# Expert blocks in the order of the experts, with unused slots out of bounds in the gather and in an indirect store by pair

**Trace summary.** How to read it: one execution, slowest core, us unless ns; L and a number is a source line. 1 busy time by engine, 2 the same in 40 slices (tenths; PEclk the granted TensorE clock), 3 DMA queues, 4 the chain that set the end, 5 groups by cost and what they waited for, 6 DMA issues and landing times. The chain is left out here.

```text
span 3290.7 us, 41076 instructions
## 1 busy us (share of the span) xinstructions
PE 3042.1 (92%) x14800; PEld 2248.1 (68%) x14800; DVE 1593.9 (48%) x2030; ACT 1186.7 (36%) x1709; POOL 1168.4 (36%) x597
## 2 busy tenths in 40 slices
PE   8999999989999989999899998999995999999992
PEld 5666666448888878874487557998644777777772
DVE  4444444431111121447545454445337777777774
ACT  3333233111111112321233222333214777777773
POOL 1100010113434334430033224224002777777774
PEclk9999999999999999999899999999997999999996
DMA  2000001211111132257310014000215999999995
GB/s 98 22 25 20 20 26 42 112 46 49 40 51 51 51 114 92 94 198 250 117 51 7 33 47 166 14 14 32 114 62 202 368 370 366 372 370 373 370 363 210
DMA packets 116005, 445.93 MB, mean 136 GB/s; under 512 B 14626, under 2 KB 15586, under 8 KB 111026
## 3 DMA queue, kind: packets, MB, share of 16 engines
q1 hardware_dynamic: 102452, 392.61, 32.4%
q0 software_dynamic: 7984, 28.66, 2.6%
q10 hardware_dynamic: 5456, 23.10, 1.7%
HBM read 400.13 MB, written 44.10 MB: 135 GB/s over the span
## 5 line engine op out<-in xcount | busy, mean ns | idle before, releaser
L3053 DVE TENSOR_TENSOR moe_w_low<-moe_raw_up,moe_w_high 128x1024 fp32r<-128x1024 f32 x288 | 438.5, 1562 | 153.2 <-ACT moe_w_high L2993 153.2
L2916 POOL TENSOR_TENSOR moe_w_low<-moe_raw_down,moe_w_high 128x1024 fp32r<-128x1024 f32 x144 | 419.5, 2944 | 143.3 <-ACT moe_w_high L3003 143.3
L2993 ACT ACTIVATE moe_w_high<-moe_raw_up 128x1024 fp32r<-128x1024 f32 x288 | 305.1, 1062 | 188.1 <-PE ps L2956 111.5
L91 PE MATMUL ps<-x1T_high,w_up_high 128*128 128x512 f32 x704 | 274.7, 390 | 3.5 <-PEq L3276 3.5
L91 PE MATMUL ps<-x1T_low,w_up_high 128*128 128x512 f32 x704 | 274.4, 390 | 0.0
L91 PE MATMUL ps<-x1T_high,w_up_low 128*128 128x512 f32 x704 | 274.3, 390 | 0.0
L2971 PE MATMUL ps<-moe_w_high,moe_x_high 128*128 128x512 f32 x576 | 228.5, 397 | 4.0 <-DVE moe_x_low L3084 4.0
L2973 PE MATMUL ps<-moe_w_high,moe_x_low 128*128 128x512 f32 x576 | 225.5, 391 | 0.0
L2972 PE MATMUL ps<-moe_w_low,moe_x_high 128*128 128x512 f32 x576 | 225.4, 391 | 0.0
L801 POOL TENSOR_TENSOR w_up_high<-w_up,consts 128x1024 fp32r<-128x1024 f32 x44 | 83.6, 1900 | 382.7 <-PE ps L91 285.2
L279 POOL TENSOR_TENSOR qkv_low<-qkv_raw,qkv_high 128x1024 fp32r<-128x1024 f32 x22 | 53.6, 2436 | 437.5 <-ACT qkv_high L578 437.5
(11 more groups left out here) (468 smaller groups left out, 6562.9 us busy)
## 6 DMA issues: line engine op xcount, KB each, us to landing
moe_raw_up<-in_w SPq DMA_DIRECT2D x288, 512.0 KB, 9.3
moe_raw_down<-in_w SPq DMA_DIRECT2D x144, 512.0 KB, 9.9
w_ada<-in_w_ada SPq DMA_DIRECT2D x48, 512.0 KB, 4.9
w_up<-in_ffn_w_up SPq DMA_DIRECT2D x22, 1024.0 KB, 4.8
w_down<-in_ffn_w_down SPq DMA_DIRECT2D x44, 512.0 KB, 3.4
y_rows<-xT ACTq DMA_DIRECT2D x36, 512.0 KB, 8.3
qkv_raw<-in_attn_w SPq DMA_DIRECT2D x22, 512.0 KB, 3.5
y_rows<-zero_rows SPq DMA_DIRECT2D x1, 8192.0 KB, 29.1
```

Of the source, the lines that this page charges most:

```text
L91: ins = pe.matmul(out, stationary, moving, start=start and n == 0, stop=stop and n == last)
L2916: pool.tensor_tensor(w_low[:, down_slot(k)], raw_down[:, k], w_high[:, down_slot(k)].bitcast(F32), ALU.subtract).then_inc(down_low, 1)
L2993: act.activation(w_high[:, up_slot(n)], raw_up[:, n], ACT.Copy).then_inc(up_high, 1)
L3053: dve.tensor_tensor(w_low[:, up_slot(n)], raw_up[:, n], w_high[:, up_slot(n)].bitcast(F32), ALU.subtract).then_inc(up_low, 1)
```

**Old kernel.**

| | before |
|---|---|
| median of three runs | 3301.88 us (3294.61 to 3303.17) |
| span of the profiled execution | 3290.7 us |
| TensorE busy | 3042.1 us (92%) |
| VectorE busy | 1593.9 us (48%) |
| ScalarE busy | 1186.7 us (36%) |
| GpSimd busy | 1168.4 us (36%) |
| DMA traffic | 445.93 MB, mean 136 GB/s |
| mean granted clock of TensorE | 0.976 |

**Computes.**

```python
def hierarchical_moe(h, w_group, b_group, w_expert, b_expert, w1, w3, w2):
    group_probs = softmax(xf @ w_group + b_group)
    p_group, g_idx = top_k(group_probs, 1)
    e_logits = take_along_axis((xf @ w_expert + b_expert).reshape(n, 4, 8), g_idx, 1)
    p_exp, e_local = top_k(softmax(e_logits), 2)
    gate = p_group * p_exp / sum(p_exp)
    flat_e = (g_idx * 8 + e_local).reshape(-1)
    order = argsort(flat_e); tok = order // 2
    xs = xf[tok]                                       # 2048 rows of 1024
    hid = silu(ragged_dot(xs, w1, sizes)) * ragged_dot(xs, w3, sizes)   # 512 wide
    ys = ragged_dot(hid, w2, sizes) * gate[order]
    return segment_sum(ys, tok, num_segments=n)

x = x + gate2 * hierarchical_moe(h2, ...)
return rmsnorm(x, final_norm_w)
```

**Patch.** Blocks now follow each other in the order of the experts (each expert has at least one block, as before, and every block loads its weights, as before). Each slot holds the number of its pair (choice x 1024 + token), and unused slots hold a number beyond the bound. The gather of rows skips those; the store becomes an indirect DMA by pair that GpSimd issues in place of ScalarE. VectorE copies the two index columns, and GpSimd's gather stands between the second and the third of its four down pieces. The last stage loads rows in plain order from SyncE. A fill of 8 MB with zeros, in an earlier stage, is gone.

```diff
@@ stage_delta
-            sp.wait_ge(zeroed, 1)
-            sp.dma_start(d["y_rows"][SLOTS_MIN:, :].rearrange("(b p) n -> p b n", p=P),
-                         zeros[:].unsqueeze(1).to_broadcast([P, tail // P, D])).then_inc(filled, 16)
...
@@ stage_route
-            then(dve.scalar_tensor_tensor(second_on[:], start, EXPERTS - 1.0, experts, ALU.add, ALU.subtract))
...
-            then(dve.tensor_tensor(base[:], base[:], row(experts, EXPERTS), ALU.add))
-            then(dve.scalar_tensor_tensor(place[:], base[:], float(P), place[:], ALU.mult, ALU.add))
+            then(dve.scalar_tensor_tensor(place[:], row(start, EXPERTS), float(P), place[:], ALU.mult, ALU.add))
...
+            then(dve.tensor_scalar(pair[:], ps[:, 3, 0:BLOCKS], UNUSED, None, ALU.add))
+            dve.tensor_copy(m.slot_pair[:], pair[:])
+            then(dve.tensor_scalar(turned_pair[:], pair[:], float(T), -float(T), ALU.is_ge, ALU.mult))
+            then(dve.tensor_tensor(pair[:], pair[:], turned_pair[:], ALU.add))
+            then(dve.tensor_copy(m.slot_token[:, 0:BLOCKS], pair[:]))
+            dve.tensor_copy(m.slot_token[:, BLOCKS:], pair[:, 0:2])
@@ stage_experts, gpsimd
-            def gather(b, s, nth):
-                pool.tensor_copy(index[s][:], m.slot_token[:, ds(b, 1)]).then_inc(indexed[s], 1)
-                pool.wait_ge(indexed[s], nth)
-                pool.tensor_tensor(spare[:], m.ident[:, 0:1], m.ident[:, 1:2], ALU.add)
+            def gather(s):
                 pool.indirect_dma_start(x[s], None, d["h2_rows"],
                                         bass.IndirectOffsetOnAxis(ap=index[s][:], axis=0)
-                                        ).then_inc(gathered[s], 16)
+                                        bounds_check=T - 1, oob_is_err=False).then_inc(gathered[s], 16)
+            def scatter(o):
+                pool.indirect_dma_start(d["y_pairs"], bass.IndirectOffsetOnAxis(ap=row_index[o][:], axis=0),
+                                        y[o], None, bounds_check=TOP * T - 1, oob_is_err=False
+                                        ).then_inc(stored[o], 16)
...
             def step(i, s, before):
                 b = 2 * i + s
-                pool.wait_ge(x_turned, b + 1)
-                gather(b + 2, s, i + 2)
                 if before:
-                    lower_down(b - 1)
+                    lower_down(b - 1, 0)
+                    pool.wait_ge(x_turned, b + 1)
+                    pool.wait_ge(indexed[s], i + 2)
+                    lower_down(b - 1, 1)
...
+                gather(s)
+                if before:
+                    lower_down(b - 1, 2)
+                if before > 1:
+                    pool.wait_ge(y_out, NH * (b - 1))
+                    pool.wait_ge(row_indexed[s], i)
+                if before:
+                    lower_down(b - 1, 3)
+                if before > 1:
+                    scatter(s)
@@ stage_experts, scalar
-            def store(b, o):
-                act.wait_ge(y_out, NH * b + NH)
-                act.dma_start(d["y_rows"][ds(b * P, P), :], y[o]).then_inc(stored[o], 16)
...
-                if before > 1:
-                    store(b - 2, s)
@@ stage_experts, vector
+            def next_index(b, s):
+                dve.tensor_copy(index[s][:], m.slot_token[:, ds(b, 1)]).then_inc(indexed[s], 1)
+
             def copy_out(b, o, nth):
                 dve.wait_ge(stored[o], 16 * nth + 16)
+                dve.tensor_copy(row_index[o][:], m.slot_pair[:, ds(b, 1)]).then_inc(row_indexed[o], 1)
@@ stage_final
-        @block.gpsimd
-        def _(pool):
...
-                    pool.indirect_dma_start(y[j][s][:], None, d["y_rows"],
-                                            bass.IndirectOffsetOnAxis(ap=m.slot[:, j, t:t + 1], axis=0)
-                                            ).then_inc(gathered[s], 16)
+            def load(t):
+                s = t % DEEP
+                if t >= DEEP:
+                    sp.wait_ge(added, t - DEEP + 1)
+                for j in range(TOP):
+                    row = j * T + t * P
+                    sp.dma_start(y[j][s][:], d["y_pairs"][row:row + P, :]).then_inc(gathered[s], 16)
```

More of the change, by code:

```diff
@@ L61 @@
 BLOCKS += BLOCKS % 2
-SLOTS = BLOCKS * P
 SLOTS_MIN = EXPERTS * P
+UNUSED = 4096.0
 HT = DE // P
@@ L1944, in stage_delta @@
         state = sb("dn_state", [P, MW])
-        zeros = sb("zero_rows", [P, D])
         junk = sb("head_square", [P, MH, MHD])
         wg = sb("w_gates", [P, 2, DT, GATE_COLS])
-        zeroed, filled = sem("rows_zeroed"), sem("rows_filled")
         more = sb("dn_more", [P, 4, MW])
@@ L2000, in _ @@
             sp.dma_start(m.dn_norm_w[:], d["dn_norm_w"].partition_broadcast(P)).then_inc(w_loaded, 16)
-            tail = SLOTS - SLOTS_MIN
-            sp.wait_ge(zeroed, 1)
-            sp.dma_start(d["y_rows"][SLOTS_MIN:, :].rearrange("(b p) n -> p b n", p=P),
-                         zeros[:].unsqueeze(1).to_broadcast([P, tail // P, D])).then_inc(filled, 16)
             for q in range(2, GATE_CHUNKS):
@@ L2008, in _ @@
                 sp.dma_start(wg[:, q % 2], d["w_gates"][q]).then_inc(wg_loaded[q % 2], 16)
-            sp.wait_ge(filled, 16)
             for s in range(2):
@@ L2077, in _ @@
             dve.memset(state[:], 0.0).then_inc(state_done, 1)
-            dve.memset(zeros[:], 0.0).then_inc(zeroed, 1)
             dve.wait_ge(loaded, 16)
@@ L2614, in stage_route @@
         slot_f = sb("slot_f", [P, TOP, TT])
-        before_end = sb("before_end", [P, BLOCKS - EXPERTS, EXPERTS])
+        before_end = sb("before_end", [P, BLOCKS, EXPERTS])
         owner = sb("owner_f", [P, BLOCKS])
-        base = sb("place_base", [P, TT, EXPERTS])
-        second_on = sb("second_on", [P, EXPERTS])
+        pair = sb("pair_f", [P, BLOCKS])
+        turned_pair = sb("pair_second", [P, BLOCKS])
         slot_block = sb("slot_block", [P, TOP, TT])
@@ L2740, in _ @@
                 then(dve.tensor_tensor(carry[:, t + 1, :], carry[:, t, :], total[:, t, :], ALU.add))
-            then(dve.tensor_scalar(blocks[:], carry[:, TT, :], 1.0 / P, (P - 1.0) / P - 1.5 + 0.5 / P,
+            then(dve.tensor_scalar(blocks[:], carry[:, TT, :], 1.0 / P, (P - 1.0) / P - 0.5 + 0.5 / P,
                                    ALU.mult, ALU.add))
             then(dve.tensor_scalar(blocks[:], blocks[:], ROUND, ROUND, ALU.add, ALU.subtract))
-            then(dve.tensor_scalar(blocks[:], blocks[:], 0.0, None, ALU.max))
+            then(dve.tensor_scalar(blocks[:], blocks[:], 1.0, None, ALU.max))
             then(dve.tensor_copy(ends[:, 0, :], blocks[:]))
@@ L2753, in _ @@
             then(dve.tensor_tensor(start, end, blocks[:], ALU.subtract))
-            experts = iota[:, 0:EXPERTS]
-            then(dve.scalar_tensor_tensor(second_on[:], start, EXPERTS - 1.0, experts, ALU.add, ALU.subtract))
             then(dve.tensor_tensor(place[:], ps[:, 1, 0:TT * EXPERTS].rearrange("p (t e) -> p t e", e=EXPERTS),
                                    carry[:, 0:TT, :], ALU.add))
-            then(dve.tensor_scalar(base[:], place[:], (P - 1.0) / 2, 1.0 / P, ALU.subtract, ALU.mult))
-            then(dve.tensor_scalar(base[:], base[:], ROUND, ROUND, ALU.add, ALU.subtract))
-            then(dve.scalar_tensor_tensor(base[:], base[:], 1.0, row(second_on[:], EXPERTS), ALU.min, ALU.mult))
-            then(dve.tensor_tensor(base[:], base[:], row(experts, EXPERTS), ALU.add))
-            then(dve.scalar_tensor_tensor(place[:], base[:], float(P), place[:], ALU.mult, ALU.add))
+            then(dve.scalar_tensor_tensor(place[:], row(start, EXPERTS), float(P), place[:], ALU.mult, ALU.add))
             for j in range(TOP):
@@ L2773, in _ @@
                                        ALU.is_equal))
-                dve.tensor_tensor(at_block[:, j], at_block[:, j], along(ids[:], BLOCKS), ALU.mult
+                dve.tensor_tensor(at_block[:, j], at_block[:, j], along(ids[:, j], BLOCKS), ALU.mult
                                   ).then_inc(blocks_marked, 1)
@@ L2777, in _ @@
                                   ).then_inc(rows_marked, 1)
[L2779 to L2784, removed]
+            then(dve.tensor_tensor(before_end[:], end.unsqueeze(1).to_broadcast([P, BLOCKS, EXPERTS]),
+                                   iota[:, 0:BLOCKS].unsqueeze(2).to_broadcast([P, BLOCKS, EXPERTS]), ALU.is_le))
+            then(dve.tensor_reduce(owner[:], before_end[:], AX_X, ALU.add))
             then(dve.tensor_scalar(owner[:], owner[:], EXPERTS - 1.0, None, ALU.min))
             dve.tensor_copy(m.owner[:], owner[:])
-            then(dve.tensor_scalar(blocks[:], end, 0.5, 0.25 - 1.0 + EXPERTS / 2, ALU.mult, ALU.add))
+            then(dve.tensor_scalar(blocks[:], end, 0.5, 0.25 - 1.0, ALU.mult, ALU.add))
             then(dve.tensor_scalar(blocks[:], blocks[:], ROUND, ROUND, ALU.add, ALU.subtract))
             dve.tensor_copy(m.last_pair[:], blocks[:, EXPERTS - 1:EXPERTS])
-            dve.memset(m.slot_token[:, BLOCKS:], 0.0)
             dve.wait_ge(tabled, 1)
```

(81 more changed lines are left out.)

**After the run.** New time over old: 1.0121, so slower.

The changed kernel takes 3337.99 us (median of four, 3336.08 to 3342.41) against 3300.89 us for the kernel before (median of four, one run more than in the table above). The ratio on record is 1.0121, with a 95% interval of 1.0106 to 1.0135 (the two medians alone give 1.0112): slower by 37 us by the medians.

What follows compares the result with a forecast made beforehand. A loop through ScalarE, GpSimd's four down pieces and TensorE's release of ring slots was taken to bound the expert stage. 3302 + 45 (34 steady blocks) - 5 (last stage) gave about 3340 us, range 3270 to 3375.

Steps and rivals of the forecast that it cites:

- A block is a loop over GpSimd's four pieces and back over TensorE and ScalarE, and the gather will lie inside it: Expert stage: four GpSimd pieces (11.79 us), then TensorE frees ring slots, releasing ScalarE; net about 1.3 us more per block.
- The gather adds its 1.8 us and 0.2 us of issue to the loop: Expert stage, between GpSimd's second and third down piece: the gather adds 1.79 us and some 0.2 us of issue per block.
- ScalarE loses its wait for the result, 0.6 us won: Expert stage: ScalarE's 0.89 us wait goes, the next slot's release takes back some 0.3, so 0.6 us won per block.
- The last stage gains 5 us: Last stage: first rows come some 5 us earlier with plain loads, as the gather's last 5.94 us were on the chain.
- If DMA traffic sets the block, it ends near 3250 us: Expert stage rival: less traffic drops a block to TensorE's 18.3 us; chance of faster by over 0.3% put at 0.22.
- The routing and the missing zero fill are even.: Before the expert stage: the routing's index arithmetic and the missing zero fill were taken as even, with no net time.

**Why the prediction was right, and where its reasons were not.**

**The main cause.** The kernel got slower by 37 us, and 27 to 30 us of that came from one step: GpSimd's gather of token rows moved between the second and third of the four weight pieces that it lowers in each block (it takes the low remainder of each piece). With the gather alone moved behind the fourth piece, the changed kernel took 3308.3 us instead of 3338.0, and was 10.4 us slower than the kernel before on the same chip (3297.9 us) instead of 37: 27 us of the loss were gone, or 30 us by the two medians. A block took 20.74 us in the changed kernel, 19.85 before, and 19.91 with the gather moved out. The rest is in the ends: 4.3 us at the end of the expert stage, of which 3.1 us are a longer DRAIN instruction of GpSimd, and 5.5 us in the last stage.

**"A block is a loop over GpSimd's four pieces and back over TensorE and ScalarE, and the gather will lie inside it": right in place and sign, wrong on the way back.** The forecast was 1.3 us more per block (its own terms give 1.4) and 3340 us; 0.9 us and 3338 us were measured. But in the kernel before, the way back did not run over TensorE's release of ring slots. From the end of GpSimd's fourth piece VectorE worked without a gap until it had written the result that ScalarE waits for, 6.28 us later in every block, and ScalarE started the next down piece 0.63 to 0.72 us behind that. The prediction gave VectorE no part in the loop.

**"The gather adds its 1.8 us and 0.2 us of issue to the loop": the sum is not made that way.** The gather does take 2.0 us between two pieces. From the first to the fourth piece the time rose by only 1.32 us, from 11.74 to 13.06, as the pieces themselves got shorter. And with the gather moved in the kernel before, its stores left as they were, that time did not rise at all (11.73 us). The way back to the next block rose by 2.33 us instead, from 8.10 to 10.43, and the kernel took 3377.4 us. What the prediction left out is that VectorE, which lowers the eight up pieces, and GpSimd, which lowers the four down pieces, do not run these instructions at the same time. With the gather among the pieces GpSimd's last two ran back to back, the VectorE piece that met them took 6.1 us instead of 2.8, and VectorE's result came 8.63 us behind the fourth piece instead of 6.28. That is the whole rise.

**"ScalarE loses its wait for the result, 0.6 us won": right in sign, wrong in size both ways.** With the gather behind the pieces, the wait's removal was worth nothing (19.91 us a block against 19.85): the way back got 0.65 us shorter and the pieces 0.72 us longer, because VectorE's last up piece then set when GpSimd's first piece could end. With the gather among them it was worth 1.44 us a block: putting ScalarE's store, with its wait for the result, back alone took the changed kernel from 3338.0 to 3383.6 us. So the two parts are not a sum: the gather cost 2.3 us a block, and taking the wait off ScalarE gave 1.4 us of that back by keeping VectorE's lag out of the next block. A plain store of the full 512 KB issued by GpSimd gave 3337.0 us, so it is ScalarE's freedom and not the indirect store that counts.

**"The last stage gains 5 us": the sign was wrong.** It lost 5.5 us. The forecast priced the gather's landing and didn't look at what VectorE's first step waits for: the norm's weight, now issued behind eight row loads. With the weight issued first the stage took 45.7 us instead of 52.0, against 46.5 before, so plain loads by themselves won at most 0.8 us. The expert stage's longer end, 4.3 us, had no term at all.

**How near 3340 came to 3338 was luck.** The blocks were to add 45 us, and between the first and the last down piece of the stage 31 us were measured; the ends were to win 5 us and lost 9.8. The two errors, 14 us too much and 15 us too little, cancelled.

**"If DMA traffic sets the block, it ends near 3250 us": rightly held unlikely.** DMA was busy 0.99 of the time at 371 GB/s, yet no wait ended on a weight load. The change took the landing time of an up piece from 9.9 to 7.1 us and the kernel got slower. With the gather moved out, gathering unused slots again (some 10 MB more) left the median at 3307.2 us against 3308.3, though two of nine runs were some 27 us slower, and eight without the added traffic were not.

**"The routing and the missing zero fill are even."** The traces differ by 3.0 us from the end of the stage that had the fill to GpSimd's first down piece. Runs vary there by as much, so this wasn't separated.

**What to carry to other kernels.**

Where VectorE and GpSimd both run two-input instructions on SBUF data, treat them as users of one resource, and look at what falls between two such instructions of one engine: a gap that looks free can change which engine goes first in the next contest, and the loser's lag counts for more than the inserted time. Put DMA issues behind the last piece that another engine waits for, not among the pieces, and keep an engine on the way back to the next block from waiting for the engine that lags. Price a reordering by where the lag goes, not by adding durations; and when loads change queues, check that the first thing the consumer needs is still issued first.

**What the runs showed of the hardware.**

**VectorE and GpSimd in turns.** An up piece (two SBUF inputs, 128x1024) takes 1.21 us alone and a down piece on GpSimd 2.35 to 2.4 us; where they meet, the one that is held ends about 1.1 us (VectorE) or 2.3 us (GpSimd) after the other's end, so nothing is shared. The Trainium skill, "SBUF — State Buffer", section "Who interferes with whom", states this: a VectorE instruction with two SBUF inputs contends with a GpSimd instruction that reads SBUF, and one fully blocks. These traces agree, 6.23 us against 1.21.

**Who goes first was not simply who started first.** The same section says that issue order decides. Here VectorE's piece stands in the trace from 2842.59 us and GpSimd's third from 2842.99 us, behind an indirect DMA from 2841.12 to 2842.96 us, and VectorE still waited for the third and for the fourth. With the gather among the pieces and the stores left to ScalarE that happened in every block (27 pieces of over 5 us out of 216), in the changed kernel in every second one (14 of 233), and before and with the gather moved out never. VectorE instructions that began during an indirect DMA that no down piece followed took the usual 1.21 us. Why GpSimd keeps its turn there stays open; starts on GpSimd are rough in these records.

**Two rhythms of one program.** The kernel with full gathers and the gather behind the pieces ran at 3304 to 3310 us in seven runs and at 3332 to 3334 us in two, with mean granted clocks of 0.972 and 0.973 in those two and 0.971 to 0.974 in the seven. In the profiled run of the second kind VectorE's pieces took 2.20 us on average, against 1.57 in the profile of the kernel that differs only in skipping the unused rows. The faster kind of this program was not profiled.

**GpSimd's DRAIN at the end of a stage.** It took 3.17 us in the three profiled kernels in which ScalarE issues the stores and 6.27 us in the five in which GpSimd does, indirect or plain, each to within 0.01 us. The stage's end, from GpSimd's last piece to the last stage's first issue, is 13.4 to 13.8 us in those, against 9.5. What the DRAIN waits for stays open.
